# Router logits in the output stage, memory rows in the rows stage, decay rows by transfer, later softplus blocks summed by GpSimd

**Profiler page.** How to read it: one execution, slowest core, us unless ns; L and a number is a source line. 1 busy time by engine, 2 the same in 40 slices (tenths; PEclk the granted TensorE clock), 3 DMA queues, 4 the chain that set the end, 5 groups by cost and what they waited for, 6 DMA issues and landing times. The chain is left out here.

```text
span 1838.4 us, 25350 instructions
## 1 busy us (share of the span) xinstructions
PE 1738.0 (95%) x9940; PEld 1328.1 (72%) x9940; DVE 643.9 (35%) x1091; ACT 320.3 (17%) x595; POOL 415.1 (23%) x569
## 2 busy tenths in 40 slices
PE   7999998998889999998998989999999999999958
PEld 6887774556679999887843637777777777777833
DVE  1371003446546664271333653222222222222107
ACT  0000001434532121313001011111111111111111
POOL 3010000110023332000000024544444444443200
PEclk8999998999989999999999789999999999999979
DMA  6676424002010000334221807999999999999647
GB/s 211 197 234 207 139 91 144 12 12 69 23 47 1 7 19 1 81 90 151 79 69 50 345 21 269 362 352 369 364 360 367 368 356 359 352 360 358 262 156 306
DMA packets 106893, 350.16 MB, mean 190 GB/s; under 512 B 17046, under 2 KB 38606, under 8 KB 87741
## 3 DMA queue, kind: packets, MB, share of 16 engines
q1 hardware_dynamic: 86644, 301.37, 45.1%
q0 software_dynamic: 20176, 47.80, 7.3%
HBM read 331.39 MB, written 34.05 MB: 199 GB/s over the span
## 5 line engine op out<-in xcount | busy, mean ns | idle before, releaser
L2204 PE MATMUL PS<-w_gu,moe_xt 128*96 128x128 f32 x2048 | 383.9, 274 | 0.0
L2203 PE MATMUL PS<-moe_xt,w_gu 128*128 128x96 f32 x1920 | 348.2, 263 | 3.9 <-DVE moe_xt L2315 3.9
L2203 PEld LDWEIGHTS PS<-moe_xt,w_gu 128*128 128x128 f32 x1920 | 291.1, 192 | 21.8 <-issue 21.8
L2204 PEld LDWEIGHTS PS<-w_gu,moe_xt 128*96 128x96 f32 x2048 | 254.8, 165 | 0.0
L352 PE MATMUL PS<-XT,in_w 128*128 128x260 f32 x1024 | 229.8, 386 | 2.0 <-PEq L2518 2.0
L2215 PE MATMUL PS<-w_d,moe_ht 128*96 128x512 f32 x512 | 230.4, 593 | 0.4 <-issue 0.4
L352 PEld LDWEIGHTS PS<-XT,in_w 128*128 128x128 f32 x1024 | 194.7, 191 | 36.2 <-issue 6.6
L2122 POOL DMA_INDIRECT rows<-scratch_h,gather_index x180 | 184.0, 1022 | 91.1 <-POOL gather_index L2115 51.5
L2215 PEld LDWEIGHTS PS<-w_d,moe_ht 128*96 128x96 f32 x512 | 78.6, 163 | 103.1 <-issue 103.1
L2321 DVE TENSOR_TENSOR moe_h<-moe_sg,PS 96x128 f32<-96x128 f32 x64 | 18.1, 283 | 349.4 <-ACT moe_sgt L2269 349.4
L2127 POOL DMA_INDIRECT scratch_expert_rows<-moe_y,moe_scol x64 | 61.0, 953 | 294.4 <-DVE moe_xt L2315 170.2
(11 more groups left out here) (442 smaller groups left out, 2081.6 us busy)
## 6 DMA issues: line engine op xcount, KB each, us to landing
w_gu<-in_w_exp_gate SPq DMA_DIRECT2D x64, 1024.0 KB, 9.5
w_gu<-in_w_exp_up SPq DMA_DIRECT2D x64, 1024.0 KB, 12.4
w_d<-in_w_exp_down SPq DMA_DIRECT2D x64, 1024.0 KB, 6.5
in_w<-in_w_in SPq DMA_DIRECT2D x16, 1024.0 KB, 7.1
fin_row<-scratch_expert_rows SPq DMA_DIRECT2D x16, 1024.0 KB, 19.3
OT<-in_cache_sb_k SPq DMA_DIRECT2D x24, 256.0 KB, 3.6
OT<-in_cache_sb_v SPq DMA_DIRECT2D x24, 256.0 KB, 3.0
in_q_spread<-scratch_q POOLq DMA_DIRECT2D x16, 256.0 KB, 4.6
```

The source lines that it names most:

```text
L2203: nc.tensor.matmul(col_major, WG[w][:, j, k, P:2 * P], xt[b][:, k, :], start=first, stop=False)
L2204: nc.tensor.matmul(row_major, xt[b][:, k, :], WG[w][:, j, k, 0:P], start=False, stop=False)
```

**Old kernel.**

| | us |
|---|---|
| median of 3 runs | 1840.32 (1839.0 to 1842.73) |
| the profiled execution's own time | 1840.18 |
| its span | 1838.4 |
| TensorE busy | 1738.0 (95%) |
| TensorE weight loads busy | 1328.1 (72%) |
| VectorE busy | 643.9 (35%) |
| GpSimd busy | 415.1 (23%) |
| ScalarE busy | 320.3 (17%) |

**Computes.**

```python
z = einsum('bqhd,bkhd->bhqk', q, k) * 64 ** -0.5 + bias          # A) stick-breaking attention, 8 heads x 64
log_keep = where(causal, log_sigmoid(-z), 0.0)
incl = lax.cumsum(log_keep, axis=3, reverse=True)                # sum over this and all later keys
a = where(causal, exp(log_sigmoid(z) + excl), 0.0)               # excl: incl without the key itself
...
gc = cumsum(g, axis=-1)                                          # B) gated DeltaNet, 8 heads x 64
decay = exp(where(tril, gc[..., :, None] - gc[..., None, :], -inf))
kk = einsum('nbhid,nbhjd->nbhij', kc * bc, kc) * decay
...
mem_k_p, mem_v_p = mem_prompt @ w_mem_k, mem_prompt @ w_mem_v    # C) attention into 256 memory tokens
...
h = layer_norm(DN_ALPHA * x + merged @ w_o, ln1_g, ln1_b)
scores = sigmoid(h @ w_router)                                   # 64 experts, 8 per token, one shared expert
routed = sum over the chosen experts of (silu(h @ gate[e]) * (h @ up[e])) @ down[e] * weight
y = layer_norm(DN_ALPHA * h + routed + shared, ln2_g, ln2_b)
```

**Change tried.**

1. Load stage: the memory rows are neither loaded nor turned here; the small loads go ahead of the second projection weights. Rows stage: it loads the memory rows and turns them with TensorE, and ScalarE copies them. Two of its three weight transfers are issued last, and the stick-breaking stage waits for each where it uses it.
2. Stick breaking: GpSimd adds up the softplus blocks that several query blocks share (three 128x128 additions a head), and TensorE multiplies minus ones by these sums: 768 columns a head instead of 1,280.
3. GDN: the decay row of each head is no longer spread over the partitions by eight products a chunk, but stored to DRAM in the preparation and read back by two broadcasting transfers a chunk.
4. Output stage: it loads the router's and the shared expert's weights and computes the logits tile by tile. The routing stage starts with the shared expert; clearing the gather buffers goes from VectorE to GpSimd.

```diff
-                sp.dma_start(xt[:, t, :], x["x_prompt"][0, t * P:(t + 1) * P, :]).then_inc(s_xl[2 + t], 16)
+                sp.dma_start(xt[:, t, :], x["x_prompt"][0, t * P:(t + 1) * P, :]).then_inc(s_xl[1 + t], 16)
             sp.dma_start(xt[0:NB, NT, :], x["x_sample"].rearrange("b o d -> (b o) d")).then_inc(s_xl[0], 16)
             wv = x["w_in"].rearrange("(p k) n -> p k n", k=KC)
-            for i in range(2):
-                sp.dma_start(g.IW[i], wv[:, :, i * 256:(i + 1) * 256]).then_inc(g.s_iw[i], 16)
-            sp.dma_start(mt[:, :, :], x["mem_prompt"].rearrange("b (t p) d -> p (b t) d", p=P)).then_inc(s_xl[1], 16)
+            sp.dma_start(g.IW[0], wv[:, :, 0:256]).then_inc(g.s_iw[0], 16)
             small = [(g.A_bc, x["gdn_A_log"]), (g.dt_bc, x["gdn_dt_bias"]), (g.sbb_bc, x["sb_logit_bias"]),
                      (g.rb_bc, x["router_bias"])]
             for dst, src in small:
                 sp.dma_start(dst[:, :], src.partition_broadcast(P)).then_inc(s_small, 16)
             for half in range(2):
                 sp.dma_start(g.nw_col[half * HD:(half + 1) * HD, :], x["gdn_norm_w"].rearrange("(p o) -> p o", o=1)).then_inc(s_small, 16)
+            sp.dma_start(g.IW[1], wv[:, :, 256:512]).then_inc(g.s_iw[1], 16)
             sp.wait_ge(s_small, 16 * (len(small) + 2))
...
         JB = len(jobs) - 2
         block = ctx.enter_context(nc.Block())
+        @block.scalar
+        def _(act):
+            quads = lambda b: g.PS[:, b, :].rearrange("p (k m) -> p k m", m=P)
+            act.wait_ge(s_mt, 1)
+            for i, b in enumerate((4, 5)):
+                nc.scalar.activation(g.MT[:, 4 * i:4 * i + 4, 0:P], quads(b), ACT.Copy).then_inc(s_mtc, 1)
+            act.wait_ge(s_mt, 2)
+            for i, b in enumerate((0, 3)):
+                nc.scalar.activation(g.MT[:, 4 * i:4 * i + 4, P:2 * P], quads(b), ACT.Copy).then_inc(s_mtc, 1)
         @block.sync
         def _(sp):
             with nc.allow_non_contiguous_dma(reason="16 columns of w_in"):
                 sp.dma_start(wba[:, :, :], x["w_in"].rearrange("(p k) n -> p k n", k=KC)[:, :, BA0:BA0 + 16]).then_inc(s_wba, 16)
             sp.dma_start(cw[:, :], x["conv_w"]).then_inc(s_cw, 16)
+            sp.dma_start(mrow[:, :, :], x["mem_prompt"].rearrange("b (t p) d -> p (b t) d", p=P)).then_inc(s_mr, 16)
             wk, wv = (x[n].rearrange("(p k) n -> p k n", k=KC) for n in ("w_mem_k", "w_mem_v"))
-            sp.dma_start(g.WMK[1], wk[:, 4:8, :]).then_inc(s_wm, 16)
-            sp.dma_start(g.WMV, wv).then_inc(s_wm, 16)
             sp.dma_start(y["conv_sample"][:, 0:2, :], x["state_gdn_conv"][:, 1:3, :]).then_inc(s_out, 16)
             sp.wait_ge(s_cp, 4)
             sp.dma_start(y["sb_k_prompt"].rearrange("b (t p) h d -> p (b t) (h d)", p=P), krows[:, :, :]).then_inc(s_out, 16)
             sp.wait_ge(s_cp, 8)
-            sp.dma_start(g.WMK[0], wk[:, 0:4, :]).then_inc(s_wm, 16)
             sp.dma_start(y["sb_v_prompt"].rearrange("b (t p) h d -> p (b t) (h d)", p=P), g.VT[:, :, :]).then_inc(s_out, 16)
+            sp.dma_start(g.WMK[0], wk[:, 0:4, :]).then_inc(g.s_wm[0], 16)
             sp.wait_ge(s_cp, 11)
             sp.dma_start(y["conv_prompt"].rearrange("b r n -> (b r) n"), crow[:, :]).then_inc(s_out, 16)
             sp.wait_ge(s_cp, 17)
             sp.dma_start(y["conv_sample"].rearrange("b r n -> b (r n)")[:, 2 * 1536:3 * 1536], g.XS[:, 1536:3072]).then_inc(s_out, 16)
             sp.dma_start(y["sb_k_sample"].rearrange("b o h d -> b (o h d)"), g.XS[:, 512:1024]).then_inc(s_out, 16)
             sp.dma_start(y["sb_v_sample"].rearrange("b o h d -> b (o h d)"), g.XS[:, 1024:1536]).then_inc(s_out, 16)
-            sp.wait_ge(s_wm, 48)
+            sp.dma_start(g.WMK[1], wk[:, 4:8, :]).then_inc(g.s_wm[1], 16)
+            sp.dma_start(g.WMV, wv).then_inc(g.s_wm[2], 16)
             sp.wait_ge(s_out, 16 * 7)
...
             ins.then_inc(s_ba, 1)
+            pe.wait_ge(s_mr, 16)
+            for m in range(2):
+                for k in range(KC):
+                    ins = nc.tensor.transpose(g.PS[:, 4 + k // 4, (k % 4) * P:(k % 4 + 1) * P] if m == 0 else
+                                              g.PS[:, (0, 3)[k // 4], (k % 4) * P:(k % 4 + 1) * P],
+                                              mrow[:, m, k::KC], g.ident[:, :])
+                ins.then_inc(s_mt, 1)
+                if m == 0:
+                    pe.wait_ge(s_cp, JB)
...
+                    pe.wait_ge(g.s_wm[0], 16)
+                if n == 1:
+                    pe.wait_ge(g.s_wm[1], 16)
+                if n == 4:
+                    pe.wait_ge(g.s_wm[2], 16)
                 for k in range(4 * half, 4 * half + 4):
                     ins = nc.tensor.matmul(g.PS[:, 7, :], g.MT[:, k, m * P:(m + 1) * P], wmv(k) if j else wmk(k),
                                            start=k == 0, stop=k == KC - 1)
...
                     pe.wait_ge(s_w, h)
+                pe.wait_ge(s_later, 3 * (h + 1))
+                block_of = lambda m, w: sp_[:, h % 2, OFF[m]:OFF[m] + w]
+                rest = {0: [(1, block_of(1, P)), (2, later[:, 0:2, :].rearrange("p c i -> p (c i)"))],
+                        1: [(1, block_of(2, P)), (2, later[:, 2, :])], 2: [(1, block_of(3, P))], 3: []}
                 for b in (0, 1, 3, 2):
-                    for m in range(b, 4):
-                        lo = (m - b) * P
-                        ins = nc.tensor.matmul(C[:, OFF[b] + lo:OFF[b] + W[b]], (g.TRI if m == b else g.nones)[:, :],
-                                               sp_[:, h % 2, OFF[m]:OFF[m] + W[m]], start=m == b, stop=m == 3)
+                    ins = nc.tensor.matmul(C[:, OFF[b]:OFF[b] + W[b]], g.TRI[:, :], block_of(b, W[b]), start=True, stop=not rest[b])
+                    for n, (first, v) in enumerate(rest[b]):
+                        ins = nc.tensor.matmul(C[:, OFF[b] + first * P:OFF[b] + first * P + v.shape[-1]], g.nones[:, :], v,
+                                               start=False, stop=n == len(rest[b]) - 1)
                 ins.then_inc(s_cum, 1)
...
                 mask(sp_, h, s_spm)
+                pool.wait_ge(s_spm, 4 * (h + 1))
+                if h >= 1:
+                    pool.wait_ge(s_cum, h)
+                piece = lambda m, n: sp_[:, h % 2, OFF[m] + n * P:OFF[m] + (n + 1) * P]
+                pool.tensor_tensor(later[:, 2, :], piece(2, 1), piece(3, 0), ALU.add).then_inc(s_later, 1)
+                pool.tensor_tensor(later[:, 0, :], piece(1, 1), piece(2, 0), ALU.add).then_inc(s_later, 1)
+                pool.wait_ge(s_later, 3 * h + 2)
+                pool.tensor_tensor(later[:, 1, :], piece(1, 2), later[:, 2, :], ALU.add).then_inc(s_later, 1)
                 if h >= 1:
...
+        @block.sync
+        def _(sp):
+            sp.wait_ge(s_gs, 4)
+            for o in range(2):
+                sp.dma_start(g.decay_dram[o].rearrange("t (c i) -> (t c) i", i=P), g.GCT[o::2, :]).then_inc(s_row, 16)
+            sp.wait_ge(s_row, 32)
         @block.vector
...
         def _(pe):
-            def decay_rows(t):
-                for h in range(H):
-                    row = t * H + h
-                    ins = nc.tensor.matmul(two(6)[:, slot(h), :], g.ident[0:NT * H, row:row + 1].to_broadcast([NT * H, P]),
-                                           g.GCT[:, :], start=True, stop=True)
-                ins.then_inc(s["gcb_done"], 1)
...
-                if l == 1 and t + 1 < NT:
-                    pe.wait_ge(s["qk_ready"], t + 1)
-                    decay_rows(t + 1)
-                if l == 2 and t:
+                if l == 1 and t:
                     out_transposes(t - 1)
                 if l == 3 and t + 1 < NT:
-                    pe.wait_ge(s["diff_ready"], t + 2)
+                    pe.wait_ge(s["qk_ready"], t + 1)
                     if t:
                         pe.wait_ge(s["ot_copied"], t)
...
-                dve.wait_ge(s["gcb_done"], t + 1)
+                dve.wait_ge(s["rows_spread"], 32 * (t + 1))
                 for sl in range(H):
                     h = head_of(sl)
-                    ins = nc.vector.tensor_scalar(E[:, sl, :], two(6)[:, sl, :], g.GC[:, t * H + h:t * H + h + 1], 0.0,
+                    ins = nc.vector.tensor_scalar(E[:, sl, :], E[:, sl, :], g.GC[:, t * H + h:t * H + h + 1], 0.0,
                                                   ALU.subtract, ALU.min)
                 ins.then_inc(s["diff_ready"], 1)
...
         @block.sync
         def _(sp):
+            def spread(t):
+                if t:
+                    sp.wait_ge(s["qk_ready"], t)
+                for o in range(2):
+                    sp.dma_start(E[:, 4 * o:4 * o + 4, :].rearrange("p c i -> p (c i)"),
+                                 g.decay_dram[o, t].partition_broadcast(P)).then_inc(s["rows_spread"], 16)
+                sp.wait_ge(s["rows_spread"], 32 * (t + 1))
+            spread(0)
             filler.load(sp)
+            spread(1)
+            spread(2)
             sp.wait_ge(filler.done, 4)
```

(100 more changed lines are left out.)

**Effect.** Faster: a run takes 1.5% less time than it did.

The changed kernel takes 1811.82 us (median; 1810.43 to 1814.08) against 1839.83 for the kernel before in the same series: ratio 0.9846, 95% interval 0.9829 to 0.9863, or 28 us faster. The spans of the profiled executions are 1810.0 and 1838.4 us, 28.4 us apart.

The account below looks back on a forecast made before the run. TensorE was taken to bound every stage touched; gains of 7 + 1 + 6 + 3 + 13 = 30 us gave 1810 us, 8 times in 10 between 1803 and 1820; about 1861 if all named risks came together.

Parts of the forecast that it names:

- Output and routing, forecast 13 us: End of output stage and routing: logits moved into TensorE's idle time run near full clock, about 9 us instead of 15.7; gain 13.
- the shared-expert products were to speed up: Routing stage: the shared-expert products ahead of the turned labels also speed up; no separate size, within the gain of 13 us.
- the expert stream would move with its stage: Stage of the experts: its weight stream pauses before it for lack of buffers, so should move too; otherwise 0 instead of 13.
- Load stage, 7 us: Load stage: without waiting for and turning memory rows it ends at about 16.5 us, the projection having started at 23.65; gain 7.
- rows stage, 1 us: Rows stage: turning the memory rows returns, about 2 us, but it no longer waits for two weight transfers; net gain 1.
- Stick breaking, 6 us net: Stick breaking: 512 fewer columns a head save 7.8 us over eight heads; GpSimd's additions hidden except at the end; net 6.
- GDN, 3 us net: GDN stage: 6 us gained from decay products removed, 3 lost at gate weights loading behind the first spread; net gain 3.
- three of four decay products leave a full TensorE: 6 gained: GDN stage: three of four decay products, 2.05 us each, leave a TensorE that is full; 6 us gained.
- 3 us lost at the start of the stage: GDN start: the first decay product stood ahead of a wait for gate weights, now loaded behind the first spread; 3 us lost.

**Why the prediction was right, and where a term was wrong.**

The prediction was 1810 us and a gain of 30; measured were 1811.8 and 28. The main cause of the measured gain is the end of the output stage: the router's logits are computed inside it. By the traces 14.8 of the 28.4 us were saved between the turning of the third row tile and the first shared-expert product, and with the output and routing part alone the kernel was 11 us faster (8 to 14).

Of the sum's terms one, GDN, missed by 3.5 us; the others, with load and rows stage taken together, held within about 1 us. That the sum came out within 2 us all the same is in part luck: stick breaking and the output stage came out 0.5 and 1.1 us better than forecast, and another 0.8 us net came from stretches that the sum did not name.

- **Output and routing, forecast 13 us: right, measured 14.1.** Idle time for the last row tile and for the router's weights, 8.2 us, became 1.0, and 80 logit products took 8.4 instead of 15.7 us. They had run at a granted clock of 0.50 (1.2 GHz) behind 11 us in which TensorE was busy for only 2.9, and now run at 1.00 (2.4 GHz) with no gap before them. One part of the argument was wrong: the shared-expert products were to speed up, but the first 32 took 15.67 us instead of 15.58, and the stretch from the first of them to the first expert product grew from 77.7 to 78.4 us. VectorE's chain of choosing and sorting sets it; the idle time of TensorE in front of the gather table rose from 5.4 to 6.4 us. What moving the clearing of the gather buffers to GpSimd is worth was not measured by itself. That the expert stream would move with its stage held: that stage and the rest take 733.1 us, 733.0 before.
- **Load stage, 7 us, and rows stage, 1 us: right in sum, 5.5 measured by the projection's end and 2.1 after.** With this part alone the kernel was 9.3 us faster. What the sum left out is that the 4 us of idle time removed ahead of stick breaking also spare some of the low clock behind it: with this part alone stick breaking took 112.3 instead of 113.7 us, at a mean clock of 0.71 instead of 0.65 in its first 18 us.
- **Stick breaking, 6 us net: the number came out (6.5), its make-up did not.** GpSimd's three sums are hidden in seven heads (11.8 instead of 12.6 us a head), and the last head waits 2.7 instead of 1.2 us, as argued. That is worth 5.2 us, in the changed kernel and with the sums alone. The other 1.3 us came at the stage's start from the load and rows part, by the clock as said above. With the sums alone that start came out 1.5 us longer, and the kernel gained only 4 us.
- **GDN, 3 us net: wrong, measured 0.5 us lost, and 1 us lost, hardly clear of noise, with this part alone (1840.7 us, ratio 1.001).** The step that failed is "three of four decay products leave a full TensorE: 6 gained". It took TensorE as the only limit of a level (the stage inverts a triangular matrix in six levels for each chunk of 128 tokens). In truth a chunk got only 0.9 to 1.4 us shorter, 3.3 in all, because VectorE came late. Its differences, eight instructions a chunk that subtract a decay row, now read SBUF instead of PSUM. That makes them faster when they are alone (1.66 instead of 2.16 us for eight), but a GpSimd mask holds one of them for its whole 2.4 us: 3.8 us for eight. With the mask started behind them they took 1.66 us, TensorE's wait went, the levels were 6.5 us shorter than before, close to the 6 forecast, and the kernel took 1809.5 us. The other term, 3 us lost at the start of the stage because the gate weights load behind the first spread of decay rows, was 3.9. Its reason held: with the weights issued 4.3 us earlier, without waiting for the spread to land but still behind it, the gate products started only 1.3 us earlier and the time stayed at 1811.8 us. Spread and weights together kept the transfer engines 84% busy at 160 GB/s, where weights alone moved 353.

The way VectorE was held is a rule of the Trainium skill, "SBUF — State Buffer", section "Who interferes with whom": VectorE's second pair of SBUF ports is GpSimd's only one, and who takes it first keeps it for the whole instruction. The traces agree (the mask starts first and takes 2.35 us, one difference takes 2.4; with the mask behind them none takes over 0.29). That a float32 tensor_scalar uses both ports only with its operands in SBUF is stated in the Trainium skill, "VectorE: DVE Perf Modes", section "Mode 2×_2P — use both read ports for one tensor"; the 2.16 us from PSUM with a mask running beside fit that.

A loss of 1.4 us in sample and merge and 1.7 gained in the first output products have no edit behind them. With the gate weights issued earlier, and with the mask started later, sample and merge took 180.2 us and the output stage up to the turning of the third row tile 72.4, both as in the kernel before. In those two kernels the output stage up to the first shared-expert product is 14.0 us shorter than before, instead of 16.5. The output products that came out faster ran at a granted clock of 1.00 instead of 0.96; what decides how long a stage's start stays at the lower clock was not tried.

**What to carry to other kernels.**

Here work that headed a stage behind a barrier and a weight load cost three times: the wait, the barrier and the lower clock behind both. Put into the idle end of the stage before, the same products took 8.4 instead of 15.7 us, and 7.2 us of idle time went. When an operand moves from PSUM to SBUF, look at what GpSimd does at that moment: the instruction can be faster alone and slower beside GpSimd's. And a product removed from TensorE is worth its time only where no other engine's chain is nearly as long; look for TensorE's waits behind the place where the product stood.

**What the hardware showed that was not expected.**

- A float32 tensor_scalar of 128x128, SBUF to SBUF, takes 0.28 us, and 2.4 us when a GpSimd mask over 128x1024 has just started. From PSUM it is not held: all 32 took 0.34 to 0.35 us, with a mask beside some of them.
- Two transfers of 256 KB that spread 2 KB rows of DRAM over 128 partitions take 5.1 us (5.5 in one trace) from the first issue until VectorE can start, and 1 MB of weights issued right behind them lands after 9.2 instead of 6.2 us.
- 4 us less of idle time ahead of a stage was worth at least 1.3 us more than the 4 us, since the products behind it spent less time at 1.2 GHz: the stage's first stretch took 17.4 or 17.5 us in four traces, instead of 18.8 to 20.3 in four.
